# First norm applied behind the products, in a fused two-block kernel on one core

**Profiler page.** The page is one execution under the profiler, slowest core; times in us unless marked ns, Lnnn a source line. Parts: engine busy times, 40 slices in busy tenths (PEclk is TensorE's granted clock), DMA queues, the critical chain, the costliest instruction groups (busy, mean ns, idle before and its releaser), DMA issues.

```text
span 915.4 us, 16459 instructions
## 1 busy us (share of the span) xinstructions
PE 900.8 (98%) x6884; PEld 809.3 (88%) x6884; DVE 648.5 (71%) x804; ACT 505.9 (55%) x747; POOL 310.3 (34%) x117
## 2 busy tenths in 40 slices
PE   8999999999999999999999999999999999999997
PEld 6998986888888878999999999999999788888886
DVE  4986748888883257768799765767565689999623
ACT  6534747455544356655566565555545466666532
POOL 3000001666665410000000006745784066666542
PEclk9999999999999999999999999999999999999999
DMA  9693463555555554545544544443455455555551
GB/s 356 219 261 139 150 230 133 213 189 187 198 200 193 190 178 169 188 153 182 192 141 178 186 92 179 145 163 124 151 205 164 166 176 188 190 189 188 185 192 46
DMA packets 32298, 163.99 MB, mean 179 GB/s; under 512 B 9154, under 2 KB 11602, under 8 KB 13794
## 3 DMA queue, kind: packets, MB, share of 16 engines
q1 hardware_dynamic: 32162, 162.89, 52.1%
q0 software_dynamic: 64, 0.08, 0.0%
HBM read 161.40 MB, written 1.57 MB: 178 GB/s over the span
## 4 chain that ended last, share of the span: by engine, by line
PE 94%; DVE 3%; ACT 1%; DMA 1%; issue 0%; SPq 0%; DVEq 0%; ACTq 0%
PE ring L1699 32%; PE acc L1799 18%; PE acc L1731 9%; PE ring L1731 9%; PE ring L1750 6%; PE acc L1732 5%; PE ring L1732 5%; PE ring L1718 1%; PE acc L1851 1%; PE acc L2008 1%; DMA raw<-wstream 1%; PE acc L1812 1%; PE acc L2104 1%; PE ring L1775 1%; PE acc L2083 0%; ACT h L736 0%
## 5 line engine op out<-in xcount | busy, mean ns | idle before, releaser
L642 POOL TENSOR_TENSOR w_lo<-raw,w_hi 128x1024 fp32r<-128x1024 f32 x101 | 290.1, 2874 | 582.8 <-ACT w_hi L690 582.6
L690 ACT CAST w_hi<-raw 128x1024 fp32r<-128x1024 f32 x284 | 297.1, 1051 | 315.2 <-PE ring L1699 124.2
L1116 DVE TENSOR_TENSOR w_lo<-raw,w_hi 128x1024 fp32r<-128x1024 f32 x183 | 228.7, 1261 | 119.5 <-ACT w_hi L690 109.9
L1699 PE MATMUL ring<-h,w_hi 128*128 128x256 f32 x1344 | 246.0, 285 | 0.6 <-issue 0.6
L1699 PEld LDWEIGHTS ring<-h,w_hi 128*128 128x128 f32 x1344 | 209.6, 192 | 2.8 <-issue 2.3
L1699 PE MATMUL ring<-h,w_lo 128*128 128x256 f32 x672 | 190.1, 283 | 0.0
L1699 PEld LDWEIGHTS ring<-h,w_lo 128*128 128x128 f32 x672 | 128.8, 192 | 0.7 <-issue 0.7
L1731 PE MATMUL acc<-h,w_hi 128*128 128x512 f32 x352 | 126.1, 400 | 0.8 <-DVE h L1193 0.8
L1731 PE MATMUL ring<-h,w_hi 128*128 128x512 f32 x352 | 124.2, 395 | 0.0
L1732 PE MATMUL acc<-h,w_lo 128*128 128x256 f32 x352 | 99.4, 282 | 0.0
L1732 PE MATMUL ring<-h,w_lo 128*128 128x256 f32 x352 | 98.7, 280 | 0.0
(11 more groups left out here) (279 smaller groups left out, 1279.9 us busy)
## 6 DMA issues: line engine op xcount, KB each, us to landing
raw<-wstream SPq DMA_DIRECT2D x142, 1024.0 KB, 4.9
u<-uconv SPq DMA_DIRECT2D x4, 426.0 KB, 10.8
toep_t<-toep SPq DMA_DIRECT2D x16, 96.0 KB, 3.5
x<-x_tok SPq DMA_DIRECT2D x2, 512.0 KB, 5.2
mem<-mem_tok SPq DMA_DIRECT2D x1, 1024.0 KB, 12.1
w_ple<-wproj SPq DMA_DIRECT2D x1, 1024.0 KB, 7.3
out_t<-y SPq DMA_DIRECT2D x4, 256.0 KB, 2.2
decay<-decay_tab SPq DMA_DIRECT2D x1, 768.0 KB, 6.6
```

The lines of the kernel that those rows point to most:

```text
L642: nc.gpsimd.tensor_tensor(w_lo[:, u % UNITS], unit_of_raw(u), as_f32(w_hi[:, u % UNITS]), ALU.subtract).then_inc(lo_ready["pool"], 1)
L690: nc.scalar.copy(w_hi[:, u % UNITS], unit_of_raw(u)).then_inc(hi_ready, 1)
L1116: V.tensor_tensor(w_lo[:, u % UNITS], unit_of_raw(u), as_f32(w_hi[:, u % UNITS]), ALU.subtract).then_inc(lo_ready["dve"], 1)
L1699: last = mm(dst, w[a], src[:, b, kt], start=n == 0 and i == 0, stop=n == kts - 1 and i == 2)
```

**Timings so far.**

| what | value |
|---|---|
| median of 3 runs | 915.89 us (915.12 to 919.35) |
| profiled execution, span | 915.4 us |
| TensorE matmuls busy | 900.8 us (98%) |
| VectorE busy | 648.5 us (71%) |
| ScalarE busy | 505.9 us (55%) |
| GpSimd busy | 310.3 us (34%) |
| HBM read | 161.40 MB |
| VectorE busy, 30 to 40 us and 40 to 50 us | 9.68 and 9.75 us |
| three products of one block of 128 channels, from 20.3 us on | 0.36 us (16 blocks make a fill) |
| DMA rate between 8 and 22 us | 405 to 432 GB/s |
| granted clock, 12 to 14, 14 to 16, 16 to 18 us | 0.89, 0.50, 0.76 |

**Task.**

```python
def rmsnorm(x, w):
    y = x * rsqrt(mean(x * x, axis=-1) + EPS)
    return y * w
...
h = rmsnorm(x, mix_pre_norm)            # (256, 1024)
u = h @ w_in                            # (1024, 3072)
u_a, u_b, hq, hk, hv, hg = columns of u, 512 each
y_conv = conformer_conv(u_a, u_b, ...)  # u_a * sigmoid(u_b), 31 taps, layernorm, silu
y_ret = retention_group(hq, hk, hv, hg) # rotary of q and k, chunkwise, silu(hg) * normed o
x = x + rmsnorm(concat(y_conv, y_ret) @ w_out, mix_post_norm)
```

**Patch.** The inverse root moves behind the first stage's products.

Channel-major x is loaded in addition to x by token. It is multiplied by the gain alone and split into `h`, in eight pieces. The products of `conv`, `qk`, `v` and `g` are then scaled by the inverse root per token: as a row `r_row` for `conv` and `g` on VectorE, through the rotary table for q and k, and as a column in ScalarE's copy for `v`. The row is made by two matmuls behind the second fill of `conv`. The first slot is loaded in two halves, its first unit is cast by ScalarE and VectorE together, 16 matmuls on constants run at the start, and the load of the memory tensor stands behind slot 2.

```diff
 STAGES = [
-    ("first_x", 0, 4, 0, "dve"), ("conv", 0, 4, 16, "dve"), ("qk", 0, 4, 16, "act"),
+    ("conv", 0, 4, 16, "dve"), ("qk", 0, 4, 16, "act"),
     ("v", 0, 1, 16, "act"), ("mem_x", 0, 1, 0, "dve"), ("v", 1, 1, 16, "act"), ("mem_x", 1, 1, 0, "dve"),
-    ("g", 0, 1, 16, "act"), ("mem_x", 2, 1, 0, "dve"), ("g", 1, 1, 16, "act"), ("mem_x", 3, 1, 0, "dve"),
+    ("g", 0, 1, 16, "dve"), ("mem_x", 2, 1, 0, "dve"), ("mem_x", 3, 1, 0, "dve"), ("g", 1, 1, 16, "dve"),
...
-            row = bass.AP(tensor=gains.tensor, offset=gains.offset + GAINS.index("mix_pre") * D, ap=[[D, 1], [1, D]])
-            sp.dma_start(pre_row[0:1], row).then_inc(load_gain["mix_pre"], 16)
-            sp.dma_start(x[:, 0], x_tok[:, 0]).then_inc(load_x[0], 16)
+            sp.dma_start(y[:, 0:4], x_ch[:, 0:4]).then_inc(load_xt[0], 16)
+            sp.dma_start(pre_col[:], pre).then_inc(load_pre, 16)
+            sp.dma_start(raw[:, 0, 0:UB], wstream[0][:, 0:UB]).then_inc(first_unit_ready, 16)
+            sp.dma_start(y[:, 4:8], x_ch[:, 4:8]).then_inc(load_xt[1], 16)
+            sp.dma_start(raw[:, 0, UB:], wstream[0][:, UB:]).then_inc(slot_ready[0], 16)
+            sp.dma_start(raw[:, 1], wstream[1]).then_inc(slot_ready[1], 16)
+            for tt in range(2):
+                sp.dma_start(x[:, tt], x_tok[:, tt]).then_inc(load_x[tt], 16)
             sp.dma_start(con[:, 0:P], consts[:, 0:P]).then_inc(load_ident, 16)
-            sp.dma_start(x[:, 1], x_tok[:, 1]).then_inc(load_x[1], 16)
-            for n in range(NSLOTS):
+            sp.dma_start(vec[:], vecs).then_inc(load_params, 16)
+            sp.dma_start(con[:, P:NPARAM], consts[:, P:NPARAM]).then_inc(load_params, 16)
+            for n in range(2, NSLOTS):
...
-                if n == 0:
-                    sp.dma_start(vec[:], vecs).then_inc(load_params, 16)
-                    sp.dma_start(con[:, P:NPARAM], consts[:, P:NPARAM]).then_inc(load_params, 16)
-                if n == 1:
+                if n == 2:
                     sp.dma_start(mem[:], mem_tok).then_inc(load_mem, 16)
...
+            pool.wait_ge(first_cast, 1)
             feed(1)
...
+                    if u in (1, 2) or u > 3 and u % 2 == 0:
                         act.wait_ge(slot_ready[(u // 2) % RAW], 16 * (u // 2 // RAW + 1))
                     if u >= UNITS:
                         act.wait_ge(pe_step, unit_step(u - UNITS))
...
+            act.wait_ge(load_pre, 16)
+            act.wait_ge(load_xt[0], 16)
+            for k in range(4):
+                A(h[:, 0, k], y[:, k], ACT.Identity, scale=pre_col[:, k:k + 1]).then_inc(xt_hi_act, 1)
+            act.wait_ge(first_unit_ready, 16)
+            nc.scalar.copy(w_hi[:, 0, 0:4], raw[:, 0, 0:4]).then_inc(hi_ready, 1)
+            fed[0] = 1
+            feed(ahead_target(0))
             for tt in range(2):
                 act.wait_ge(load_x[tt], 16)
                 mean_square("mix_pre", tt, x[:, tt], q_tok[:, tt])
                 deviation("mix_pre", tt)
-            turned_hi("first", 0)
-            feed(1)
-            for k in range(1, 4):
-                turned_hi("first", k)
-            feed(ahead_target(0))
             act.wait_ge(load_mem, 16)
...
-                wait_gate_slot(act, "conv", j)
-                A(gate_tmp[:, gate_slot("conv", j), 0], bank("conv", j)[:, 1], ACT.Sigmoid).then_inc(gate_done, 1)
+                wait_read(act, "conv", j)
+                gate = gate_tmp[:, gate_slot("conv", j), 1]
+                A(gate, gate, ACT.Sigmoid).then_inc(gate_done, 1)
...
+            def v_out(j):
+
+                wait_fill("v", j)
+                act.wait_ge(pre_inverse, 2)
+                for tt in range(2):
+                    n = NORM["mix_pre", tt]
+                    ins = A(v_ret[:, tt, 256 * j:256 * j + 256], bank("v", j)[:, tt], ACT.Identity,
+                            scale=sums[:, 2, n:n + 1])
+                ins.then_inc(freed["act"], 1)
+
+            def g_out(j):
+
+                wait_fill("g", j)
+                wait_read(act, "g", j)
+                g = g_ret[:, 2 * j:2 * j + 2]
+                A(g, g, ACT.Silu).then_inc(g_ready, 1)
+
+            v_out(0)
...
-            V.memset(rstd[0:1, 0:P], 1.0).then_inc(ones_ready, 1)
-
-            dve.wait_ge(pre_spread, 1)
+            V.memset(rstd[:, 0:P], 1.0).then_inc(ones_ready, 1)
+
+            def first_lo(k):
+
+                V.scalar_tensor_tensor(out=h[:, 1, k], in0=y[:, k], scalar=pre_col[:, k:k + 1],
+                                       in1=as_f32(h[:, 0, k]), op0=ALU.mult, op1=ALU.subtract).then_inc(xt_lo, 1)
+
+            dve.wait_ge(load_pre, 16)
+            for k in range(4):
+                dve.wait_ge(xt_hi_act, k + 1)
+                first_lo(k)
+            dve.wait_ge(first_unit_ready, 16)
+            V.tensor_copy(w_hi[:, 0, 4:8], raw[:, 0, 4:8]).then_inc(first_cast, 1)
+            dve.wait_ge(load_xt[1], 16)
+            for k in range(4, 8):
+                V.tensor_scalar(h[:, 0, k], y[:, k], pre_col[:, k:k + 1], None, ALU.mult).then_inc(xt_hi_dve, 1)
+            for k in range(4, 8):
+                dve.wait_ge(xt_hi_dve, k - 3)
+                first_lo(k)
+            feed(ahead_target(0))
             for tt in range(2):
-                dve.wait_ge(load_x[tt], 16)
-                normed(x, "mix_pre", tt, t_full)
-            for k in range(4):
-                turned_lo("first", k)
-            feed(ahead_target(0))
+                n = NORM["mix_pre", tt]
+                dve.wait_ge(dev_ready, n + 1)
+                V.reciprocal(sums[:, 2, n:n + 1], sums[:, 1, n:n + 1]).then_inc(pre_inverse, 1)
             dve.wait_ge(load_params, 32)
...
+            dve.wait_ge(row_spread, 1)
+            V.tensor_copy(r_row[:], st[:, 0:S]).then_inc(row_ready, 1)
+            dve.wait_ge(row_ready, 1)
+
             dve.wait_ge(pad_ready, 1)
             for j in range(4):
                 gates[0] += 1
+                dve.wait_ge(pe_step, fill_step(fi("conv", j)))
+                gated = gate_tmp[:, gate_slot("conv", j)]
+                V.tensor_tensor(gated, bank("conv", j), over(r_row[:], 2), ALU.mult).then_inc(freed["dve"], 1)
                 feed_behind("conv", j)
                 wait_gate(gates[0])
-                V.tensor_tensor(conv_in[:, j, CW - 1:CW - 1 + S], bank("conv", j)[:, 0], gate_tmp[:, gate_slot("conv", j), 0],
-                                ALU.mult).then_inc(freed["dve"], 1)
+                V.tensor_tensor(conv_in[:, j, CW - 1:CW - 1 + S], gated[:, 0], gated[:, 1],
+                                ALU.mult).then_inc(conv_gated, 1)
                 if j == 1:
                     wait_gain("mem")
                     dve.wait_ge(load_mem, 16)
                     for tt in range(2):
                         normed(mem, "mem", tt, t_full)
-                wait_read(dve, "conv", j)
+                dve.wait_ge(conv_gated, j + 1)
                 tiles_in[0] = j + 1
                 taps(4)
...
+            after(link(V.tensor_tensor(rope[:], rope[:], over(r_row[:], 2), ALU.mult)))
             rope_of(0, q_raw)
...
+            def g_scaled(j):
+
+                dve.wait_ge(pe_step, fill_step(fi("g", j)))
+                V.tensor_tensor(g_ret[:, 2 * j:2 * j + 2], bank("g", j), over(r_row[:], 2), ALU.mult
+                                ).then_inc(freed["dve"], 1)
+
+            g_scaled(0)
...
-                    for n, (w, part_of) in enumerate(((w_hi, 0), (w_lo, 0), (w_hi, 1))):
+                    for n, (w, part_of) in enumerate(passes):
                         if n == 0:
                             pe.wait_ge(hi_ready, u + 1)
-                        if n == 1:
+                        if w is w_lo:
                             pe.wait_ge(lo_ready[LO_ENGINE[u]], lo_count(u, LO_ENGINE[u]))
                         for kt in range(KT):
-                            if i == 0 and n == 0 and kt % 4 == 0:
-                                pe.wait_ge(t_hi, 4 * TURNS.index(stage) + 3 + kt // 4)
-                            if i == 0 and n == 2 and kt % 4 == 0:
-                                wait_turned(stage, 2 + kt // 4)
+                            if i == 0 and n == 0:
+                                wait_hi(kt)
+                            if i == 0 and part_of:
+                                wait_lo(kt)
                             last = mm(b[:, i], w[:, u % UNITS, kt], h[:, part_of, kt], start=n == 0 and kt == 0,
...
-            pe.wait_ge(load_gain["mix_pre"], 16)
-            for half in range(2):
-                last = mm(sc[half][:], rstd[0:1, 0:P], pre_row[0:1, 512 * half:512 * half + 512], start=True, stop=True)
-            last.then_inc(pre_spread, 1)
+            for _ in range(16):
+                mm(sc[2][:, 0:P], rstd[:, 0:P], rstd[:, 0:P], start=True, stop=True)
+
+            def first_hi(kt):
+                if kt < 4:
+                    pe.wait_ge(xt_hi_act, kt + 1)
+                else:
+                    pe.wait_ge(xt_hi_dve, kt - 3)
```

(73 more changed lines are left out.)

**Effect.** The edit cost 0.88% of the run time.

The changed kernel takes 924.18 us (median of 6 runs, 922.94 to 925.58). The kernel before, run beside it, takes 915.67 us (median of 6, 911.62 to 919.35). The ratio is 1.0088 with a 95% interval of 1.0067 to 1.0109, so 8.5 us slower, with 6.1 to 10.0 us inside the interval. The forecast of 920.2 us had the side right and the size too small: it has 4.3 us, about half of what was measured, and 924.18 us lies 0.3 us inside the upper end of its range.

The account below looks back on a forecast made before the run. TensorE's matmuls were taken to bound the kernel. With unit 8 about 4 us late and nothing later giving time back, the sum was 915.9 + 4.3, so 920.2 us, range 915.5 to 924.5.

Parts of the forecast that it names:

- two holes, at units 4 and 8: TensorE waits: third pair near 27.3 us where it was near 26.1, unit 8 near 41.5 in place of 37.7.
- the second hole: Ahead of unit 8: VectorE's operations add up to about 14.2 us against TensorE's 11.6; unit 8 about 4 us late.
- the early start: At the front: products could start near 8 us, first pair ends near 17.5 in place of 20.30, some 2.7 gained.
- the first hole: Ahead of unit 4: memory load near 22 us, ScalarE's squares and cast near 26, TensorE resumes near 27.3.
- no more is lost: Behind unit 8: VectorE needs only 4.4 to 5.8 us per pair, so no further loss.
- the fall of the clock: In a hole of TensorE: a lower clock could add 1 us.

**Why the prediction was right in its range and too small in its size.**

**The main cause.** The change makes VectorE do more in the conv stage, and puts it in front of the low parts of the weights that TensorE needs next. VectorE runs in a fixed order, so TensorE waits for the low part of unit 4, with which its third pair of units starts (2.4 us), for that of unit 8, the first behind the conv stage (2.0 us), and for a bank that VectorE frees late, ahead of the second fill of `g` (1.2 us). How far a trace is behind is read at one mark, the start of VectorE's first product on the output projection's sum. It comes at 135.75 us in the kernel before and at 141.63 in the changed one, 5.9 us later, and 6.7 us later in a second pair of traces (135.70 and 142.39). With the same work and the same loads, and only the order on VectorE and ScalarE changed, so that the low parts of units 4 to 7 and the product for `g` come early and the norm of the memory tensor late, that became 1.7 us. That kernel took 920.12 us (ratio to before 1.0041, 1.0021 to 1.0061) in place of 924.18 us (1.0088, 1.0067 to 1.0109). So the order is shown to make most of the loss at the mark and about half of the loss in time.

**Right: two holes, at units 4 and 8.** The prediction set the third pair at 27.3 us and unit 8 at 41.5 us; they came at 28.36 and 42.12. It found the second hole by adding up VectorE's operations between the two, about 14.2 us against the 11.6 that TensorE needs; 13.8 us were measured. With the norm of the memory tensor moved behind the taps, TensorE did not wait at unit 8.

**Wrong: the early start was to gain 2.7 us.** The prediction let the first pair end near 17.5 us. It ended at 19.5 us, and at 20.5 in the second trace, against 20.3 and 19.2 in the two traces of the kernel before. In the seven traces of kernels whose start is as in the change, the mean is 19.8 us, which is that of the two before. First products start at 8.4 to 10.4 us in place of 12.9 and 13.1, and all of that is given back. The second half of x lands near 10.6 us, the first VectorE operation on it takes 1.6 us because it runs beside a GpSimd operation, and TensorE has half clock (a granted clock of 0.50) from 9.8 to 16.6 us. That is 6.8 us; the kernel before had 3.4 us of it (13.5 to 17.0 us) in one trace and none at its start in the other. The timeline of TensorE after the change shows it: 12 products take 3.07 us, about 0.24 us apart, where 16 take 2.07 us a little later, 0.12 us apart.

```profile
12.29 3.07 PE L1785 MATMUL ring<-h,w_hi 128*128 128x256 f32 x12 [1.53 <-DVE h L1254]
15.16 1.77 PE L1785 MATMUL ring<-h,w_lo 128*128 128x256 f32 x8
16.76 2.07 PE L1785 MATMUL ring<-h,w_hi 128*128 128x256 f32 x16
```

An earlier end of the first pair would not have counted in full either. In the second trace of the kernel before it came 1.1 us sooner and the mark 0.05 us sooner. With the norm of the memory tensor moved it came 0.9 us sooner than in the changed kernel, and the third pair still started at 28.48 us. With the low parts, the norm and the g product moved, holding GpSimd back until VectorE has its high parts of x made it 2.6 us later, and the mark only 0.4 us later.

**Partly wrong: what holds the first hole.** The prediction let the memory tensor's load and ScalarE's squares of it set the time, and named VectorE's order beside them. With the casts of units 4 and 5 put ahead of those squares, TensorE waited 2.37 us just the same, so VectorE's order alone was enough. But the other path is close behind. With the norm moved, VectorE was done with the row's product at 26.3 us and waited 0.94 us for ScalarE's cast of unit 4, because the memory tensor had landed at 23.4 us. Both paths have to be shortened for the third pair to start earlier.

**Wrong: that "no more is lost" behind unit 8.** The product for g was put behind VectorE's root of the layer norm (1.75 us) and a product on the conv output (1.22 us), while TensorE's next g fill needs the bank that it frees. That cost 1.4 us. With this product ahead of the root the wait was gone.

**The sum.** By its own starts the prediction has unit 8 late by 3.8 us (41.5 - 37.7); the other 0.5 us of its 4.3 have no term of their own, unless they stand for the fall of the clock that it says could add 1. Measured are 4.5 us at unit 8 (42.12 - 37.70, and 0.1 us by which the first products run slower there). The early start, overrated by 2 us, is for the most part not in this difference, since VectorE and the memory tensor hold the third pair either way. With the 1.4 us of the g product the loss at the mark is 5.9 us. Between that or the 6.7 us of the second pair and the 8.5 us of the medians (6.1 to 10.0) some 2 us are not settled. A wait of 0.5 us near 371 us, for a low part from VectorE, stands in both traces of the changed kernel and in none of the kernel before. The spans of the two pairs of traces differ by 7.5 and 6.5 us, so part of the rest may be scatter between executions. The mean granted clock of timed runs was 0.992 to 0.996 for the changed kernel and mostly 0.997 to 1.000 for the one before, and the longer half clock at the start is in that mean. How much half clock was paid where TensorE had work was not measured, and so this part is open. The extra 1 MB was not tried by itself. The 1.7 us left at the mark after the reordering are the row's two matmuls (0.4 us), the stop at unit 8 (1.7 us with its restart) and 0.5 us later, most of it a wait of 0.41 us for a DMA, less the 1.0 us by which the first pair ended earlier there.

**What to carry to other kernels.**

To scale behind a product instead of ahead of it moves work from the prologue, where the bottleneck engine has little to do anyway, into its steady stream. Before such a move, add up the helper engine's program between the moments at which the bottleneck needs something from it, operation by operation: about 14 us of work between two needs 11.6 us apart is a hole, whatever the engine's average load is (VectorE's was 71%). Put what the bottleneck needs next in front of what only has to be done sometime. Closing one hole alone may only move it: with the low parts of units 4 and 5 put ahead of the row, the wait of 2.4 us at unit 4 came back as one of 2.3 us at unit 6. And do not count an earlier start in full when a helper engine sets the times behind it.

**What the runs showed of the hardware.**

**VectorE and GpSimd hold each other up.** Beside a GpSimd product a VectorE operation of 0.26 us took 1.6 us, and two low parts took 5.60 us in place of 2.35, while GpSimd's three products took 6.64 us in place of 5.66. A move that kept one VectorE operation clear of GpSimd stalled the next group by 2.1 us (3.78 against 1.66). The Trainium skill, page "SBUF — State Buffer", section "SBUF: two separate sides", says that the two share a pair of ports under an exclusive lock, and that whichever starts first keeps it for its whole instruction. The trace of the changed kernel agrees: the stalled operation ended at 12.2 us, just behind the GpSimd one at 12.1.

**A wait of 2 us may or may not bring half clock.** The granted clock behind the first hole was 1.00 in both traces of the changed kernel. In the kernel with the casts of units 4 and 5 ahead of the memory squares it fell to half from 27.5 to 30.9 us, around the end of a wait of the same 2.37 us. Waits of 2.33 and 1.92 us ahead of unit 6, in two kernels with early low parts, had half clock behind them too. After the 2.37 us the half clock cost TensorE about 1.3 us by the end of unit 7, but a shorter wait for VectorE at unit 8 gave that back (0.44 us in place of 1.99). The Trainium skill, page "TensorE: Matmul & The Clock Gate", Part 1, says that the slow state is the default one and that activity lifts it, and that the gate's window runs free and does not start over with the kernel. That the same wait met both outcomes here fits this.

**A wide stage runs at two rates.** In 50 us of the stage between 146 and 300 us (190 to 240 us) TensorE ran 290 matmuls in one trace and 285 in another, 172 and 175 ns each, in both kernels and at a granted clock of 1.00. In the kernel before this makes 2.3 us by the next sum, whose first product comes at 327.6 us in one trace and at 329.9 in the other, from marks 0.05 us apart. No cause was found.
